# A fifth place for expert weights over constants that are reloaded for the next mixer

**Profile.** One profiled execution on the slowest core, in us unless ns is written; L12 is line 12 of the kernel. 1 busy time (PEld: TensorE's weight loads), 2 busy tenths in 40 slices (PEclk: granted clock), 3 DMA queues, 4 the chain that ended last, 5 costly groups with the idle time before them and its releaser, 6 DMA issues.

```text
span 2387.5 us, 31163 instructions
## 1 busy us (share of the span) xinstructions
PE 2092.9 (88%) x13416; PEld 1321.9 (55%) x13417; DVE 666.0 (28%) x1420; ACT 426.4 (18%) x830; POOL 0.2 (0%) x4
## 2 busy tenths in 40 slices
PE   6998998676767999967667799999998999999996
PEld 4785744332334684423233378886554678885553
DVE  4884331010102223101001244313211543224222
ACT  3142121000001312101000024212111234103111
POOL 0000000000000000000000000000000000000000
PEclk9999999999999999999999999999999999999999
DMA  9756789999999447999999942219999542249996
GB/s 401 294 227 271 311 331 425 426 426 426 426 426 426 170 179 304 425 426 426 427 426 426 426 171 99 106 71 396 416 424 425 246 176 106 106 190 405 424 424 267
DMA packets 68663, 770.16 MB, mean 323 GB/s; under 512 B 7616, under 2 KB 8128, under 8 KB 10176
## 3 DMA queue, kind: packets, MB, share of 16 engines
q1 hardware_dynamic: 68256, 768.20, 78.0%
q10 hardware_dynamic: 288, 0.26, 0.0%
HBM read 767.38 MB, written 1.05 MB: 322 GB/s over the span
## 4 chain that ended last, share of the span: by engine, by line
PE 68%; DMA 27%; DVE 3%; ACT 1%; issue 1%; SPq 0%; ACTq 0%; DVEq 0%
DMA slab<-in_triples 26%; PE psum L519 17%; PE psum L551 14%; PE psum L2210 8%; PE psum L2242 6%; PE psum L870 5%; PE psum L2124 4%; PE psum L2138 1%; DMA slab<-in_dense 1%; PE psum L622 1%; PE psum L1429 1%; PE psum L2171 1%; PE psum L2150 1%; PE psum L923 1%; PE psum L2184 0%
## 5 line engine op out<-in xcount | busy, mean ns | idle before, releaser
L2210 PE MATMUL psum<-slab 128*32 128x512 f32 (+1 forms) x3840 | 459.8, 600 | 216.6 <-DMA slab<-in_triples 206.3
L519 PE MATMUL psum<-slab 128*128 128x128 f32 (+4 forms) x2616 | 470.7, 338 | 5.4 <-DVE slab L2025 3.5
L519 PEld LDWEIGHTS psum<-slab 128*128 128x128 f32 (+1 forms) x2616 | 385.2, 191 | 108.7 <-issue 73.3
L2210 PEld LDWEIGHTS psum<-slab 128*32 128x32 f32 x3840 | 148.6, 110 | 523.4 <-DMA slab<-in_triples 310.4
L551 PE MATMUL psum<-slab 128*128 128x256 f32 x1504 | 334.2, 382 | 5.2 <-ACT slab L2431 2.3
L551 PEld LDWEIGHTS psum<-slab 128*128 128x128 f32 x1504 | 286.4, 191 | 51.5 <-issue 9.7
L2242 PE MATMUL psum<-slab 128*32 128x512 f32 (+1 forms) x1920 | 223.2, 596 | 2.0 <-DMA slab<-in_triples 2.0
L2281 DVE TENSOR_TENSOR slab<-psum,slab 128x512 f32<-128x512 f32 (+1 forms) x44 | 24.6, 558 | 636.6 <-PE psum L2210 485.6
L2124 PE MATMUL psum<-slab 128*128 128x256 f32 x704 | 167.9, 380 | 1.2 <-DVE slab L2285 1.2
L2124 PEld LDWEIGHTS psum<-slab 128*128 128x128 f32 x704 | 126.1, 189 | 20.9 <-issue 5.0
L2251 ACT ACTIVATE slab<-psum,slab 128x128 f32<-128x128 f32 x176 | 66.1, 456 | 317.7 <-PE psum L519 317.7
(11 more groups left out here) (445 smaller groups left out, 1420.4 us busy)
## 6 DMA issues: line engine op xcount, KB each, us to landing
slab<-in_triples SPq DMA_DIRECT2D x360, 1536.0 KB, 26.3
slab<-in_dense SPq DMA_DIRECT2D x73, 2048.0 KB, 10.3
slab<-in_pairs SPq DMA_DIRECT2D x14, 2048.0 KB, 9.1
slab<-in_pairs SPq DMA_DIRECT2D x4, 1024.0 KB, 26.7
slab<-in_dense SPq DMA_DIRECT2D x2, 1680.0 KB, 29.8
slab<-in_vec SPq DMA_DIRECT2D x1, 2589.5 KB, 33.0
slab<-in_pairs SPq DMA_DIRECT2D x8, 256.0 KB, 26.0
slab<-in_pairs SPq DMA_DIRECT2D x4, 512.0 KB, 9.9
```

Source lines behind the costliest of these rows:

```text
L519: ins = mm(out_ap, lhs, rhs, start=(n == 0), stop=(n == len(pairs) - 1), skip_group_check=True)
L2210: ins = mm(psum[WIN * g:WIN * g + WIN, n, :], xg[:, k, WIN * g:WIN * g + WIN], weights_of(w, j, g, extra), start=(k == 0), stop=(k == KD - ...
```

**Timings so far.**

| what | value |
|---|---|
| time, median of 3 runs | 2391.49 us (2389.97 to 2392.21) |
| the profiled execution's own time, its span | 2389.14 us, 2387.5 us |
| TensorE (PE) busy | 2092.9 us, 88% |
| DVE, ACT busy | 666.0 us, 426.4 us |
| moved by DMA | 770.16 MB, mean 323 GB/s |
| shares of the chain that ended last | PE 68%, DMA 27% |
| transfers of triples (slab<-in_triples) in that chain | 26% |
| issues of triples | 360 of 1536 KB |
| GB/s of the slices 298 to 358 us and 895 to 955 us (starts of phases 1 and 2) | 311, 304 |
| GB/s of the slices 1611 to 1671 us and 2149 to 2208 us (starts of phases 3 and 4) | 396, 405 |
| GB/s of full slices | 424 to 427 |

**Reference program.**

```python
def hier_moe(h, wg, bg, we, be, w1, w3, w2):      # layers 0 and 1, expert width 512
    ...                                           # top group, then top 2 of its 8 experts
    def expert_block(args):
        xi, e = args
        hid = jax.nn.silu(xi @ w1[e]) * (xi @ w3[e])
        return hid @ w2[e]
    ...

def second_block(x, ...):                         # layers 2 and 3, expert width 256
    for l in range(DEPTH):
        mix = _token_mixer(x, ...)
        x = _layernorm(alpha * x + mix, ln1_g[l], ln1_b[l])
        ffn = _hier_moe(x, ...)
        x = _layernorm(alpha * x + ffn, ln2_g[l], ln2_b[l])
    return x
```

**Patch.** A fifth place of 3072 words lies over the columns `off16` to `rw_21` of the constants, which are sorted to the end. It is filled after the router of the layer has been read, between two ring fills (before ring fill 7 in kind 1, before ring fill 8 in kind 2), and it holds the last part of the first triple (kind 1) or every thirteenth part (kind 2). The constants that the next mixer reads are loaded again in the next mixer's fills: 672 columns behind the first one of the second mixer, 1980 columns behind the first two of the third and the fourth. Their readers wait for them. The warm-up matmuls read other columns.

```diff
+DEAD = ("rot_a", "rot_i", "low64", "blk16")
+LENT = ("off16", "all64", "cum64", "conv1", "half", "run", "rw1",
+        "causal", "strict", "ntail", "nones", "rot_m", "conv2_0", "rw_20", "conv2_1", "rw_21")
+LENT_AGAIN = {0: ("half", "rw1"), 1: ("causal", "rw_21"), 2: ("causal", "rw_21")}
...
-        EARLY_AT = (AO + 800, AO + 800 + 3072, AO + 800 + 13152, AEND + 1)
+        EARLY_AT = (AO + 800 + 3072, AO + 800 + 13152, AEND + 1, AO + 800, VEC + vec_at[LENT[0]][0])
+        LATE = len(EARLY_AT) - 1
...
             if kind == 1:
-                return j - 8 if i == 0 and j >= 8 else None
+                return j - 7 if i == 0 and j >= 7 else None
             n = (6 * i + j + 3) % (NP + len(EARLY_AT))
...
-        EARLY_LAST = {1: 4, 2: 5}
+        EARLY_FIRST, EARLY_LAST, LATE_LAST = {1: 7, 2: 5}, {1: 4, 2: 5}, {1: 7, 2: 8}
...
-                    first = 8 if kind == 1 else 5
-                    for m in range(first, first + len(EARLY_AT)):
+                    for m in range(EARLY_FIRST[kind], EARLY_FIRST[kind] + LATE):
...
                         if early_of(kind, i, j) is not None:
-                            if n * i + j >= n + 3:
+                            if n * i + j >= EARLY_FIRST[kind] + len(EARLY_AT):
                                 early_fill(i, j, at[1] - n * i)
                             continue
                         if ring_fill == EARLY_LAST[kind]:
                             early_fills()
+                        if ring_fill == LATE_LAST[kind]:
+                            sp.wait_ge(sems["router_ready"], 2 * (kind - 1) + l + 1)
+                            m = EARLY_FIRST[kind] + LATE
+                            early_fill(m // n, m % n, at[1] - n * i)
...
+            def lent_again(m, free_at):
+
+                if free_at > at[2]:
+                    sp.wait_ge(sems["unit_done"], free_at)
+                    at[2] = free_at
+                (first, _), (last, width) = (vec_at[n] for n in LENT_AGAIN[m])
+                sp.dma_start(vec[:, first:last + width], a["vec"][:, first:last + width]).then_inc(sems["constants_in"], 16)
...
-                    phase(gla_fills, GLA_FREE, GLA_UNITS)
-                experts(l, 1)
+                    phase(gla_fills[0:1], GLA_FREE[0:1], 0)
+                    lent_again(0, lent_until)
+                    phase(gla_fills[1:], GLA_FREE[1:], GLA_UNITS)
+                lent_until = experts(l, 1)
             for l in range(2):
-                phase(mix2_fills(l), MIX2_FREE, MIX2_UNITS)
-                experts(l, 2)
+                fills = mix2_fills(l)
+                phase(fills[0:2], MIX2_FREE[0:2], 0)
+                lent_again(1 + l, lent_until)
+                phase(fills[2:], MIX2_FREE[2:], MIX2_UNITS)
+                lent_until = experts(l, 2)
...
         def dve_gla(q):
             q.skip("unit_done", 13)
+            q.e.wait_ge(sems["constants_in"], q.due("constants_in", 16))
...
-                mm(psum[:, bank, :], ident, view(VEC + vec_at["cum64"][0], 512), start=True, stop=True, skip_group_check=True)
+                mm(psum[:, bank, :], ident, view(VEC, 512), start=True, stop=True, skip_group_check=True)
...
             u.need(13)
+            if l == 0:
+                q.skip("constants_in", 16)
+            q.e.wait_ge(sems["constants_in"], q.due("constants_in", 16))
             pe_mla_rotate(q)
...
         def dve_mix2(q, l):
             q.skip("unit_done", 16)
+            q.e.wait_ge(sems["constants_in"], q.due("constants_in", 16))
...
-    packed = {n: packed[n] for n in EARLY + tuple(n for n in packed if n not in EARLY)}
+    packed = {n: packed[n] for n in EARLY + tuple(n for n in packed if n not in EARLY + DEAD + LENT) + DEAD + LENT}
```

More of the change, by code:

```diff
@@ L213 @@
 router_ready router_read router_turned route_pre route_exp route_done tokens_turned tokens_ready ranks_ready place_ready
-early0_in early1_in early2_in early3_in spread_in windows_ready gathered xg_half xg_ready half_ready silu_ready hid_ready hid_turned hidT_ready results_ready gated_ready gated_turned gatedT_ready sum_done
+early0_in early1_in early2_in early3_in early4_in spread_in windows_ready gathered xg_half xg_ready half_ready silu_ready hid_ready hid_turned hidT_ready results_ready gated_ready gated_turned gatedT_ready sum_done
 mla_norm sb_pre sb_soft sb_rev sb_prob
@@ L310, in after @@
             return -(-at // size) * size % (NR * SLOT)
-        EARLY_AT = (AO + 800, AO + 800 + 3072, AO + 800 + 13152, AEND + 1)
+        EARLY_AT = (AO + 800 + 3072, AO + 800 + 13152, AEND + 1, AO + 800, VEC + vec_at[LENT[0]][0])
+        LATE = len(EARLY_AT) - 1
+        assert EARLY_AT[LATE] + PART <= VEC + vec_w
         def early_of(kind, i, j):
             if kind == 1:
-                return j - 8 if i == 0 and j >= 8 else None
+                return j - 7 if i == 0 and j >= 7 else None
             n = (6 * i + j + 3) % (NP + len(EARLY_AT))
             return n - NP if n >= NP else None
-        EARLY_LAST = {1: 4, 2: 5}
+        EARLY_FIRST, EARLY_LAST, LATE_LAST = {1: 7, 2: 5}, {1: 4, 2: 5}, {1: 7, 2: 8}
         SPREAD = (HO, HO + 512, HO + 1024, HO + 1536, AO + 800 + 17204, VEC + vec_at["rot_a"][0])
@@ L438, in experts @@
                     at[1] += n
+                return used[LATE]
+            def lent_again(m, free_at):
[4 more added lines that the diff above has]
+                sp.dma_start(vec[:, first:last + width], a["vec"][:, first:last + width]).then_inc(sems["constants_in"], 16)
             for l in range(2):
```

**Estimate beforehand.** The prediction took weight transfers to bound the expert phases; filling their starting pauses would save 2 x 3.7 + 2 x 2.3 = 12 us, reloads nothing: 2391.5 - 12 = 2379.5 us, between 2375 and 2387.

**After the run.** Run time stayed within half a per cent, up by 0.29%.

The changed kernel takes 2398.57 us (median of 8 runs, 2395.28 to 2400.48) against 2390.56 us of the kernel before (8 runs beside it). The ratio is 1.0029, with a 95% interval of 1.0020 to 1.0038: it became slower by about 8 us where 12 us of gain were forecast. The profiled execution took 2400.1 us, its span is 2398.4 us.

The account below looks back on a forecast made before the run.

Parts of the forecast that it names:

- What bounds the phases: Four expert phases: weight transfers set the end; the channel is full at about 425 GB/s except one pause near the start.
- in front of the first part that waits for a ring slot, so it falls into the pause: Phase starts: the fifth place's 1536 KB part, 3.7 us, falls into the pause, whole in first kind, 2.3 us in second.
- the second phase like the first and the fourth like the third: Expert phases: gains read from phases one and three carried over by alike slice rates, 2 x 3.7 + 2 x 2.3 us.
- 2.3 us of gain: Third expert phase: only 0.45 + 1.85 = 2.3 us of idle channel can take the fifth place's part.
- The reloads at nothing: Mixers' first slots: three constant reloads, 0.8 and twice 2.4 us of channel, put at nothing since the channel is often idle.
- The way in which the forecast saw the time end slower: Part misses the pause and reloads hold up the mixers: 2391.5 + 0.8 + 2 x 2.4, about 2397 us; slower had 0.07.
- The size of the gain: Four expert phases: everything behind the part moves forward, 2 x 3.7 + 2 x 2.3 = 12 us in all.

**Why the prediction was wrong.**

The main cause: all weights pass through a ring of 6 slots, filled in program order by one queue. The change puts a fifth place beside the ring and so takes parts out of it, and with that it moved the unit at which every later expert phase begins in the ring; there, early weights wait for slots that are still in use. With only the ring's position put back, and the fifth place, the reloads and the waits all kept, the kernel took 2378.0 us instead of 2398.6 us. So the shift cost 20.6 us and hid a gain of 13.3 us (2391.3 to 2378.0 us). Without the change, and with only the ring's first slot moved, the kernel before went from 2391.3 to 2411.7 us.

- **What bounds the phases: right.** The forecast held that the transfers of weights set the end of an expert phase and that the channel (the DMA engines that carry them) is full but for a pause near the start, so that what is lost or won at the start arrives at the end. It did, in both directions: the phase whose places beside the ring were filled 22 us late (23.5 us after its first ring part, before 2.0 us) ended 7.2 us later, at a channel that was full all the way between.
- **The step that failed: that the part for the fifth place is issued "in front of the first part that waits for a ring slot, so it falls into the pause".** This was read from the first phase, and is true there alone. The first phase became 2.8 us shorter. An expert phase begins with a pair of experts and goes on with triples. In the second phase the first triple part already had to wait for the pair's first slot (it went out at 923.50 us, 18.2 us after the pair's last weights), and the fifth place, issued behind it, went out at 923.87 us, after a pause of some 17 us; TensorE then waited 14.9 us for triple weights and the phase became 3.0 us longer. With the ring's position put back the fifth place went out at 903.77 us and the phase became 3.2 us shorter.
- **The assumption that hid it: the second phase like the first and the fourth like the third, by the rates of transfer in the kernel before.** The forecast had no term for the ring's position. (The slice of the first phase's start, 298 to 358 us, moved 331 GB/s and not 311 as the table before says; 311 is the slice ahead of it. The second phase's 304 is less like it than it seemed.) The phases' starts were alike before because 116 and 40 ring parts brought the ring to places where the pair's last unit ended on a part's boundary. With 115 and 37 parts it ends elsewhere. The count of ring parts stood in the diff (one more place in the cycle), and the positions follow from it by arithmetic, without a run.
- **The largest loss was in the third phase, +7.2 us,** where the forecast had 2.3 us of gain. There the second ring part met the output projection's weights; the sync engine waited 22.5 us for it, and the four places beside the ring, which were free, stood behind that wait. They were filled 23.5 us after the first ring part instead of 2.0 us, and the channel was idle for 8.7 of the 20 us from 1630 us on. With the first slot moved in the kernel before, the same phase shows the same wait (22.5 us) and loses 7.3 us.
- **The fourth phase** gained 0.8 us instead of 2.3, no more than a phase differs between kernels that should be alike (up to 1.3 us); with the ring's position put back it gained 2.9 us. By the ring's arithmetic only the part just ahead of the fifth place had to wait there. No run took this phase by itself, so that reason is argued and not shown.
- **The reloads at nothing: right.** With the reloads, their waits and no fifth place the kernel took 2389.8 us beside 2391.3 us, a ratio of 0.9983 to 1.0002. In the changed kernel the three mixers with a reload took the same time as before to 0.02 us. The way in which the forecast saw the time end slower, a part that misses the pause and reloads that hold up the mixers, at 2397 us, came near the measured time by luck: its price was that of the reloads, which cost nothing, and none was put on the missed pause.
- **The size of the gain: right in the sum, in part by luck.** With the ring's position put back the four phases gave 2.6, 3.2, 3.2 and 2.9 us, 11.9 us where 12 were forecast as 3.7, 3.7, 2.3 and 2.3: the first two were put too high and the last two too low, each by at most 1.1 us, which is within what a phase differs between kernels that should be alike. Whether part of the 3.7 us is lost on the way stays open. In the third phase the pause may have been larger than its share of busy time says: by the rates of its two stages, 386 and 224 of 425 GB/s, it is 0.5 + 2.4 = 2.8 us.

In the changed kernel the full channel moved 424 to 426 GB/s in every phase, and what it lost at a phase's start it did not make up: the third phase lost 7.2 us. The Trainium skill, page "DMA: Bandwidth & Descriptors", section "Where 436 GB/s comes from", gives 435.2 GB/s as the ceiling of the 16 ports; the 424 to 426 GB/s of the trace stay just under it.

**What to carry to other kernels.**

When a queue of transfers through a ring is changed by even one piece, write down the ring's position at the start of every later phase, before and after: a count of pieces is also a shift of all that follows, above all where pieces of two sizes share the ring. A queue that issues in program order waits as a whole: here four free places stood 22.5 us behind one piece that had to wait. A free place behind such a piece is as good as taken. And a saving that was read from one phase is checked in the others by what stands ahead of it in the queue there, not by how alike their rates look.

**What the runs showed of the hardware that was not expected.**

The start of the program varied between executions with the granted TensorE clock. Stages of the changed kernel, then of the kernel with the reloads and without the fifth place (columns: us; busy us of PE, PEld, DVE, ACT, POOL; granted clock, DMA share, GB/s):

```profile
0.00:65.00 65.00, 47.42 (x231) 33.32 (x233) 28.27 (x65) 22.92 (x44) 0.20 (x4) 0.92 0.97 403
```

```profile
0.00:65.00 65.00, 47.09 (x226) 32.32 (x228) 27.92 (x64) 22.83 (x44) 0.20 (x4) 0.89 0.97 403
```

In the kernel before this stage has a granted clock of 0.97, a mean between the two levels of 1.2 and 2.4 GHz, and its first group of 32 input matmuls, behind the wait for the first weights, takes 7.18 us; in the changed kernel it takes 8.86 us, and 6.93 us once the clock is full. With the two groups behind it, it makes up 24.2 us before (7.18 + 9.95 + 7.03) and 29.2 us in the changed kernel (8.86 + 10.71 + 9.60), which is as much as the first pair's start differs and a little more. The first pair of experts begins at 318.1 us with 0.97, at 318.5 us twice with 0.95, at 322.4 us with 0.92 and at 323.2 us with 0.89. These are one execution each of five kernels; the eight executions of the changed kernel show the same: spans from 2398.8 us at a mean granted clock of 0.985 to 2393.6 us at 0.989. So a single profiled span is uncertain by some 5 us, and phases are better compared by their lengths than by their ends.

Reloading 2.4 MB of constants (336 and twice 990 KB) cost nothing that shows: in the kernel with the reloads and without the fifth place the third mixer took 261.23 us, before 261.22 us. Behind the last triple the channel has time to spare: there it moved 284 GB/s from 1380 to 1390 us and 2 GB/s in the 10 us after. The second mixer took 149.24 us in that kernel instead of 150.86 us; the 1.6 us are the 32 matmuls ahead of the pair, 3.84 us instead of 5.47 us.
